# Layer 0's fine attention levels and diagonal in four column tiles of 32, in a two-layer hybrid decoder step

**Profile.** The page is one execution under the profiler, slowest core; times in us unless marked ns, Lnnn a source line. Parts: engine busy times, 40 slices in busy tenths (PEclk is TensorE's granted clock), DMA queues, the critical chain, the costliest instruction groups (busy, mean ns, idle before and its releaser), DMA issues. The chain is left out here.

```text
span 1590.0 us, 26072 instructions
## 1 busy us (share of the span) xinstructions
PE 1493.3 (94%) x8922; PEld 1254.9 (79%) x8922; DVE 1186.8 (75%) x2595; ACT 824.1 (52%) x1837; POOL 247.6 (16%) x430
## 2 busy tenths in 40 slices
PE   6999999899999989998999999989989999999985
PEld 5979787667888868898898988867768778787764
DVE  4555587957786897967887798985968777587785
ACT  4734353445555544546665665563636464645451
POOL 5010113001330200012111111120002210000012
PEclk9999999999999999999999999999999999999998
DMA  6464455345476542547864864853585685655651
GB/s 190 132 174 114 137 153 147 109 128 155 139 176 185 149 124 65 150 118 178 235 153 126 231 179 134 233 141 93 160 215 152 162 207 124 176 141 141 172 154 60
DMA packets 312190, 242.78 MB, mean 153 GB/s; under 512 B 32808, under 2 KB 283500, under 8 KB 311900
## 3 DMA queue, kind: packets, MB, share of 16 engines
q1 hardware_dynamic: 302140, 208.28, 48.4%
q0 software_dynamic: 9920, 32.84, 7.5%
HBM read 180.40 MB, written 64.97 MB: 154 GB/s over the span
## 5 line engine op out<-in xcount | busy, mean ns | idle before, releaser
L1438 PE MATMUL bank<-h,w 128*128 128x268 f32 (+1 forms) x4752 | 835.6, 330 | 26.8 <-ACT w L856 22.0
L1438 PEld LDWEIGHTS bank<-h,w 128*128 128x128 f32 x4752 | 700.3, 191 | 103.6 <-issue 32.9
L872 DVE TENSOR_TENSOR w<-w_raw,w 128x1024 fp32r<-128x1024 f32 x132 | 160.9, 1219 | 43.9 <-ACT w L856 43.3
L841 PE MATMUL bank<-s_w_out,s_yt_hi 128*128 128x512 f32 (+2 forms) x544 | 168.3, 399 | 3.2 <-DVE s_ys L2499 2.5
L856 ACT ACTIVATE w<-w_raw 128x1024 fp32r<-128x1024 f32 x132 | 138.7, 1051 | 18.7 <-DMA w_raw<-in_ssd_w_in_dram 18.6
L1516 DVE SCALAR_TENSOR_TENSOR conv<-before_conv,cw,conv 128x260 f32<-128x260 f32 (+2 forms) x216 | 125.3, 580 | 4.2
L841 PEld LDWEIGHTS bank<-s_w_out,s_yt_hi 128*128 128x128 f32 (+2 forms) x544 | 96.2, 180 | 30.1 <-issue 4.2
L841 PE MATMUL bank<-g_w_out,g_ot_hi 128*128 128x512 f32 (+2 forms) x288 | 97.7, 428 | 0.0
L841 PE MATMUL bank<-s_w_out,s_yt_lo 128*128 128x512 f32 x240 | 94.7, 395 | 0.0
L2288 ACT ACTIVATE s_decay<-s_decay,t_ac 128x128 f32<-128x128 f32 (+1 forms) x288 | 85.4, 379 | 1.2
L1920 DVE COPY_PREDICATED g_attn<-g_lmask,bank 128x128 f32<-128x128 int32 (+1 forms) x208 | 60.7, 292 | 32.6 <-PE bank L1902 24.4
(11 more groups left out here) (246 smaller groups left out, 2528.9 us busy)
## 6 DMA issues: line engine op xcount, KB each, us to landing
w_raw<-in_ssd_w_in_dram SPq DMA_DIRECT2D x80, 512.0 KB, 4.2
w_raw<-in_gla_w_in_dram SPq DMA_DIRECT2D x48, 512.0 KB, 4.0
s_decay<-kept_acd SPq DMA_DIRECT2D x32, 512.0 KB, 8.3
w_raw<-in_ssd_w_out_dram SPq DMA_DIRECT2D x30, 512.0 KB, 4.1
g_chunk<-kept_gq SPq DMA_DIRECT2D x32, 448.0 KB, 4.9
s_chunk<-kept_sq SPq DMA_DIRECT2D x32, 384.0 KB, 4.9
kept_sq<-stage SPq DMA_DIRECT2D x80, 134.0 KB, 4.3
kept_sq<-stage SPq DMA_DIRECT2D x40, 256.0 KB, 4.7
```

Source lines behind the costliest of these rows:

```text
L841: last = pe.matmul(bank[0:r, :], yt[a][:, k, 0:r], wo[:, b, 512 * half:512 * half + 512], start=(k + a + b == 0), stop=(k == tiles - 1 and ...
L872: dve.tensor_tensor(self.part(i, 1), self.raw(i), hi, ALU.subtract).then_inc(self.w_lo, 1)
L1438: last = pe.matmul(bank[:, 0:n], w[:, p.tile % 2, a, k, :], h[:, b, k, c:c + n], start=(i == 0), stop=(i == len(terms) - 1))
```

**Old kernel.**

- median of 3 runs: 1593.02 us (1591.62 to 1597.14)
- profiled execution, its own time: 1591.7 us
- its span, from the first to the last instruction: 1590.0 us
- PE busy: 1493.3 us, 94% of the span
- DVE busy: 1186.8 us, 75%
- ACT busy: 824.1 us, 52%
- POOL busy: 247.6 us, 16%

**Computes.**

```python
def gla_chunk_step(S, inp):
    q, k, v, g = inp
    bcum = jnp.cumsum(g, axis=1)
    causal = jnp.tril(jnp.ones((c, c), dtype=bool))[None, :, :, None, None]
    decay = jnp.exp(jnp.where(causal, bcum[:, :, None] - bcum[:, None], -jnp.inf))
    attn = jnp.einsum('bihk,bjhk,bijhk->bhij', q, k, decay)
    o = jnp.einsum('bhij,bjhv->bihv', attn, v) + jnp.einsum('bihk,bhkv->bihv', q * jnp.exp(bcum), S)
```

**Change tried.** Only events with s > 0 change. The five fine levels (h = 16 to 1) and the diagonal are made as products of 32 columns by 32: for each of the six, the four blocks of 32 on the diagonal of the chunk, each into its own 32 partitions of bank L1, where the six lie side by side as 192 columns. DVE masks all of them by one product with near_masks (g_near_masks), adds the six with one reduction, and four copies put the four blocks into g_attn. Level 0 and level 1 stay as they were, with their masked write. GpSimd makes near_masks from the masks and the identity, in eight small copies, at the end of `prepare`. With s = 0 only the diagonal's place in the bank changes (its first columns instead of columns 384 on).

```diff
+SUB = 32
...
-def gla_masks(s):
-
-    return [0, 1, 2, 3] if s == 0 else [0, 2, 3, 4, 5, 6]
+def gla_parts(s):
+
+    return 4 if s == 0 else 3
...
+            near=sb("near_masks", [P, 6, SUB]), prod=sb("near_masked", [P, 6, SUB]), sums=sb("near_attn", [P, SUB]),
...
-    CONSTS = 10 + 3 * 11 + 2
+    CONSTS = 10 + 3 * 11 + 2 + 2 * P // SUB
...
+        for j in range(0, P, SUB):
+            pool.wait_ge(consts, n)
+            pool.tensor_copy(t["near"][j:j + SUB, 0:5, :], mask[j:j + SUB, 2:7, j:j + SUB]).then_inc(consts, 1)
+            pool.wait_ge(consts, n + 1)
+            pool.tensor_copy(t["near"][j:j + SUB, 5, :], self.m["ident"][j:j + SUB, j:j + SUB]).then_inc(consts, 1)
+            n += 2
...
     def pe_levels(self, pe, u, s):
...
+        for li in range(2):
+            h = 64 >> li
+            for j in range(0, P, 2 * h):
+                last = pe.matmul(L[0][j:j + h, j + h:j + 2 * h], E[:, li, j:j + h], t["Eq"][:, li, j + h:j + 2 * h],
                                  start=True, stop=True)
...
+        last.then_inc(self.levels, 1)
+        for i in range(6):
+            for j in range(0, P, SUB):
+                k, q = (E[:, i + 2, j:j + SUB], t["Eq"][:, i + 2, j:j + SUB]) if i < 5 else (
+                    x[:, 1, j:j + SUB], x[:, 0, j:j + SUB])
+                last = pe.matmul(L[1][j:j + SUB, SUB * i:SUB * (i + 1)], k, q, start=True, stop=True)
+        last.then_inc(self.levels, 1)
...
     def dve_levels(self, dve, u, s):
...
+        dve.copy_predicated(t["G"][:, :], t["mask"][:, 0, :].bitcast(I32), self.L[0][:, 0:P]).then_inc(self.attn_part, 1)
         dve.wait_ge(self.levels, 2 * e + 2)
-        dve.copy_predicated(g[:, :], self.m["ident"][0:n, 0:n].bitcast(I32),
-                            self.L[1][0:n, 3 * P:3 * P + n]).then_inc(self.attn, 1)
+        dve.tensor_tensor(t["prod"][:, :, :], self.L[1][:, 0:6 * SUB].rearrange("p (i c) -> p i c", i=6),
+                          t["near"][:, :, :], ALU.mult).then_inc(self.attn_part, 1)
+        dve.wait_ge(self.attn_part, part + 2)
+        dve.tensor_reduce(t["sums"][:, :], t["prod"][:, :, :].rearrange("p i c -> p c i"), mybir.AxisListType.X,
+                          ALU.add).then_inc(self.attn_part, 1)
+        dve.wait_ge(self.attn_part, part + 3)
+        for j in range(0, P, SUB):
+            last = dve.tensor_copy(t["G"][j:j + SUB, j:j + SUB], t["sums"][j:j + SUB, :])
+        last.then_inc(self.attn, 1)
```

More of the change, by code:

```diff
@@ L1726, in prepare @@
         pool.tensor_tensor(mask[:, 0, :], mask[:, 0, :], mask[:, 1, :], ALU.add).then_inc(consts, 1)
-        assert n + 1 == self.CONSTS
+        n += 1
+        for j in range(0, P, SUB):
[4 more added lines that the diff above has]
+            n += 2
+        assert n == self.CONSTS
     def states(self, out, i):
@@ L1892, in pe_levels @@
             pe.wait_ge(self.added, 2 * (e - 1))
[L1893 to L1902, removed]
-                                 start=True, stop=True)
-            if half:
-                last = pe.matmul(L[1][0:n, 3 * P:3 * P + n], x[:, 1, :], x[:, 0, :], start=True, stop=True)
-            last.then_inc(self.levels, 1)
+        if s == 0:
+            for li in range(nl):
+                last = pe.matmul(L[0][0:n, li * P:li * P + n], E[:, li, 0:n], t["Eq"][:, li, 0:n], start=True, stop=True)
+            last.then_inc(self.levels, 1)
+            pe.matmul(L[1][0:n, 0:n], x[:, 1, :], x[:, 0, :], start=True, stop=True).then_inc(self.levels, 1)
+            return
@@ L1908, in dve_levels @@
+        last.then_inc(self.levels, 1)
     def dve_levels(self, dve, u, s):
         t, e, n = self.t, ev(u, s), step_cols(s)[1]
-        g, mk = (t["G0"], t["mask0"]) if s == 0 else (t["G"], t["mask"])
-        masks = gla_masks(s)
+        part = sum(gla_parts(q) for _, q in EVENTS[:e])
         if e:
             dve.wait_ge(self.o_done, e)
[L1914 to L1921, removed]
@@ L1922, in dve_levels @@
-        dve.wait_ge(self.attn_part, part + len(masks))
-        dve.wait_ge(self.levels, 2 * e + 2)
-        dve.copy_predicated(g[:, :], self.m["ident"][0:n, 0:n].bitcast(I32),
-                            self.L[1][0:n, 3 * P:3 * P + n]).then_inc(self.attn, 1)
+        dve.wait_ge(self.levels, 2 * e + 1)
+        if s == 0:
+            for li in range(4):
+                if li:
+                    dve.wait_ge(self.attn_part, part + li)
+                dve.copy_predicated(t["G0"][:, :], t["mask0"][:, li, :].bitcast(I32),
+                                    self.L[0][0:n, li * P:li * P + n]).then_inc(self.attn_part, 1)
+            dve.wait_ge(self.attn_part, part + 4)
+            dve.wait_ge(self.levels, 2 * e + 2)
+            dve.copy_predicated(t["G0"][:, :], self.m["ident"][0:n, 0:n].bitcast(I32),
+                                self.L[1][0:n, 0:n]).then_inc(self.attn, 1)
+            return
```

**Effect.** Run time went down by 1.0%.

The changed kernel takes 1578.6 us (median of 4 runs, 1575.4 to 1581.9) against 1594.3 for the kernel before in runs beside it (4 runs, 1591.6 to 1597.1): a ratio of 0.9898, with an interval of 0.9882 to 0.9914. It is faster by 16 us, where 26 were forecast. The profiled execution took 1581.9 us with a span of 1580.2.

The account below looks back on a forecast made before the run. TensorE was taken to set the pace; 0.89 us saved in each of 32 events gives 28.5 us, less a tenth lost in waits 26 us, so 1567 us from 1593.0, with a range of 1557 to 1585.

Parts of the forecast that it names:

- The terms on TensorE: Per event, twelve wide passes (1.34 us) give way to 48 narrow ones (0.45 us), saving 0.89 us.
- the return to the full array: TensorE going from tiles to full width: a gap and long first pass, only moved behind the new tiles, cancelling.
- rival 2: TensorE's passes cannot start closer than some 25 ns, whatever the tiles: saves 4.5 us, 1588.5 us; chance 0.13.
- rival 1: On TensorE two tiles run side by side but not four: saves 16.6 us, about 1577 us; chance 0.13.
- Rival 3: One column tile's load or stream blocks the next on TensorE: 48 passes cost 1.63 us, 1602 us; chance 0.04.
- The terms on VectorE: Gather replacing six masked copies ends 0.4 to 0.9 us sooner per event; costed at nothing for the end.
- the cover at L1996: TensorE reaches L1996 1.5 us after the attention matrix is ready; 1.0 us or more would remain after the change.
- a tenth to reappear in waits that are there already: Of TensorE's 28.5 us, a tenth returns in waits for ACT's weights and the norms, leaving 26 us net.
- its own last test: Prediction is wrong if the narrow passes' distance is right but the time is off by over 8 us: waits took it.
- rival 4: TensorE gets its 28 us, but half goes into waits for VectorE, ACT or DMA: 1579 us; chance 0.06.

Follow-up runs that it names:

- e3: Changed kernel with the 24 narrow products issued tile by tile, six in one column tile before the next: 1591.7 us, ratio 0.9974.
- e2: Kernel before with only TensorE's narrow tiles, VectorE's seven masked copies kept: 1580.4 us, ratio 0.9906.
- e5: Changed kernel without VectorE's near gather (product, reduction and four copies left out): 1581.1 us, ratio 0.9919.
- e12: Changed kernel with ACT's turn of the last event's output ahead of its two decay operations: 1572.0 us, ratio 0.9844.
- e11: Kernel before with ACT's turn of the last event's output ahead of its two decay operations: 1591.0 us, ratio 0.9977.
- e1: Changed kernel again, nothing edited: 1577.5 us, ratio 0.9895.
- e7: Changed kernel with two products issued per column tile in turn instead of one: 1582.0 us, ratio 0.9913.
- e4: Changed kernel with level 0 also made in column tiles of 32: 1575.5 us, ratio 0.9867.

**Why the prediction was right and where it was wrong.**

**The terms on TensorE: right.** 0.89 us per event was forecast, 0.94 to 0.97 came: 31 x 0.95 = 29.5 us between first and last event. The twelve passes of one tile that were to take 0.41 to 0.45 us side by side took 0.48, 10 ns for each of the 48; the return to the full array cost 0.13, as forecast. With the 0.48 the sum gives 1.34 - 0.48 = 0.86 us; the other 0.09 it didn't have. Half of it is that the new passes begin before level 1's last ones have started. The other half is the return, which was to cancel: it holds up the second transpose by 0.06 us (0.17 behind the first instead of 0.11), where it held up the second wide pass by 0.10. The reading that carried this was four narrow passes of level 1; they spoke rightly against the floor of rival 2. The Trainium skill's floor of 25 ns between two starts ("TensorE: Matmul & The Clock Gate", "Wait — 56ns, not 53.3ns?") is not one across column tiles here: 48 passes in 0.48 us. Its ratio of 3.07 for four row tiles (the same page, Part 3) would have given 0.53 us, with the 34 ns that the prediction estimated for a pass of one tile. e3 measures that pass: 32 ns. 48 x 32 = 1.54 us against 0.48 is 3.2 times, so the ratio of the page nearly holds for these column tiles, and the four tiles do slow each other: a round of four passes takes 40 ns, not 32. Rivals 1 and 2 are out by these 0.48 us. Rival 3 is out in this kernel, but its mechanism is what e3 shows if the tiles aren't taken in turn, at 1.2 us for the 48 passes (rival 2's figure) instead of its 1.63: the pattern of issue, which the prediction mentions in half a sentence, was worth 14 us.

**The terms on VectorE: right in sum, one mis-sized.** The gather took 1.92 us, a saving of 0.46 at the low end of the 0.4 to 0.9. The reduction was put at 0.35 us by the rate of a plain operation and takes half as much again:

```profile
L1943 DVE TENSOR_REDUCE g_near_attn<-g_near_masked x32: 489/511/526, 119.8 to 688.5; 128x32 f32<-128x192 f32 x32
```

The four copies take 0.78 us together, at the upper bound, 0.20 each. The saving was costed at nothing for the end, and the runs agree as far as they can tell: 3 us by e2's median, with intervals that overlap. But the reason given, the cover at L1996, was half of it. In most events VectorE didn't get the time at all, since the wait for g_ot_hi took it (4.18 and 4.19 us to the same point).

**The step that failed: "Of the 28.5 us I expect a tenth to reappear in waits that are there already".** TensorE's idle time between the events grew by 8.8 us, three tenths of 29.5, where 5 was to be the most. Both kernels have nearly all of it in two places, from the 10th event to the 15th and from the 24th on: there 22.3 of 23.1 us before and 30.6 of 31.9 now. The starts of the events show the same. From the first to the 10th the stretch got 8.1 us shorter in 9 steps, from the 15th to the 24th 8.7 in 9, some 0.93 a step; from the 10th to the 15th it got 2.3 us longer where 4.75 were to come off, and from the 24th to the last only 1.3 shorter where 7.6 were. On top came the clock: stretches with a granted clock of 0.5, that is 1.2 GHz, make up 23.9 us there, where they made up 13.7, and in 10.2 us more at half the clock a busy TensorE loses up to 5.1; its busy time fell by 24.6 us, 4.9 less than 29.5. The prediction has no term for the clock. So 29.5 - 8.8 - 5.1 = 15.6 us, and the stretch is 15.8 us shorter (569.5 for 585.3). By its own last test, the distance right and the time off by over 8 us, the forecast of 1567 fell, and the time, 1578.6, is the one worked out for rival 4 (1579), to which 6 in 100 were given. The range held it because it took in rivals 1 and 4; in rival 4's account all of the lost 14 us are waits, and here some 9 are.

Of rival 4 the mechanism is shown in part. The added waits are for things of ACT and VectorE, and less work in VectorE's gather doesn't take them away (e5). ACT's queue has a share: moving one task of 0.36 us ahead of two that wait gave 5.8 us of idle time back (e12). But the same move gave 2.6 us in the kernel before (e11). Without the move the change adds 32.4 - 23.1 = 9.3 us of idle time (e1), with it in both kernels 26.6 - 20.5 = 6.1. So the late turn explains some 3 us of the added idle time, by one profile of each kernel. e2 says the same from the other side: VectorE works and waits for g_ot_hi there as before, and TensorE's idle time is no shorter than in the change (34.8 us, 2.6 of them more for the matrix).

The other 6 us stay open, and so does the added half-clock time, which e12 still has (27.3 us against e11's 13.7). The largest waits in it are those that the prediction named, for the norm and for ACT's weights: 7.9 and 8.0 us in e12, 6.8 and 6.2 before. No run takes them away. What the prediction left out is a look at ACT's queue behind the work that gets shorter; VectorE's wait there was in the trace, 6.6 us in 18 waits, but it was no wait of TensorE's.

**Smaller points.** VectorE's busy time fell by 9.9 us (10 to 15 forecast), TensorE's by 18.4 in the whole span and by 24.6 between the events (some 25). GpSimd's eight copies left no mark: e2, which has none of them, starts its first event of 128 rows at 116.4 us, e1 at 115.4 and the profiled change at 117.4.

**What to carry to other kernels.**

Small products on disjoint diagonal blocks belong in column tiles, issued round the tiles and not tile by tile; the price of a pass was then about a third of one in a single tile (10 ns against 32). When such a cut has worked on the bounding engine, follow the shortened piece on each helper engine as well: if the point behind it comes no sooner, look for a ready task queued behind one that waits, and move it ahead. Expect part of a large gain to be lost while the engine reaches the same norms and weights sooner: here nearly all of it went in the stretches where TensorE waited already, so read the share from them and don't take a flat tenth.

**What the runs showed of the hardware.**

- Four column tiles run beside each other at 10 ns a pass in turn and 23 ns tile by tile (e3), against 32 ns in one tile alone (e3). Going from two passes to four in a tile at a time costs 0.10 us in an event, 0.03 of them within the 48 passes (e7).
- The gap from the last pass in a tile of 64 columns to the first in a tile of 32 is 0.15 us, and making level 0 in tiles of 32 takes that much off the event (e4). The return to the full array takes 0.13 us from the last narrow pass's start to the next wide one's.
- A reduction of 192 numbers a partition along a strided axis takes 511 ns, where the product of the same 192, read from a bank, takes 351.
- Half-clock time is not settled by a wait alone. TensorE waits 1.4 us for the load of a sample state in both kernels (1.43 us at 357.5 before, 1.38 at 353.5 in the change). Here are 3.4 us around that wait and the 3.4 behind them, before and then changed, columns as above:

```profile
357.30:360.70 3.40, 1.97 (x9) 0.99 (x8) 1.04 (x4) 0.36 (x1) 0.00 (x0) 1.00 0.94 366
360.70:364.10 3.40, 3.40 (x14) 2.13 (x13) 2.34 (x5) 0.00 (x0) 0.72 (x1) 1.00 0.18 63
```

```profile
353.30:356.70 3.40, 2.02 (x9) 0.99 (x8) 1.03 (x4) 0.35 (x1) 0.00 (x0) 1.00 0.96 375
356.70:360.10 3.40, 3.40 (x9) 2.02 (x8) 1.53 (x3) 0.00 (x0) 0.73 (x1) 0.51 0.16 57
```

  With nearly the same busy time around it (2.02 and 1.97 us) the clock fell behind it in the change, to 0.51 (the level of 1.2 GHz), for 3.4 us in which TensorE was fully busy, and in the kernel before it did not. e1 has the fall too, at 353.8 us, with 1.97 us busy around its wait. So this part of what the gain lost came with no longer wait, and nothing in these rows tells in advance at which wait the clock falls.
